# Transposed 32x32 inverse blocks by a second product on TensorE in place of a transpose on VectorE

### Which function is being tuned?

```
m     = where(strict, beta_i * kk * decay, 0)
a_mat = m + eye
sol   = triangular_solve(a_mat, rhs, lower, unit_diagonal)   # w_val, k_cd
u     = w_n - k_cd_n @ s ;  o = q_dec @ s + qk @ u ;  s = s * c_decay + k_tail^T @ u
```

### Which lines change?

For each chunk TensorE makes the transposed result as well: `pairs` and `step_z` issue a second set of 32 products, with the operands exchanged, into the other half of the same PSUM bank. VectorE then takes both halves in one instruction of 512 columns (the mask, the added unit and the subtraction), and the transposes on VectorE are gone. The constants get a second 32-column mask.

```diff
-        pair32 = consts[:, CPAIR:CPAIR + 32]
+        pair32 = consts[:, CPAIR:CPAIR + 64].rearrange("p (a j) -> p a j", a=2)
...
             def first_blocks(c):
                 v.wait_ge(s("dl_z"), c + 1)
-                upper = TU[c][:, HALF:2 * HALF]
-                link(v.tensor_tensor(heads32(upper), heads32(bank(4 - 2 * c)[:, 0:HALF]), pair32.unsqueeze(1).to_broadcast([P, H, 32]),
-                                     ALU.mult))
-                link(v.tensor_tensor(heads32(upper), heads32(upper), unit32.unsqueeze(1).to_broadcast([P, H, 32]), ALU.add))
-                v.transpose(TU[c][:, 0:HALF], upper).then_inc(s("dl_tu"), 1)
+                tu = TU[c].rearrange("p (a x j) -> p a x j", a=2, j=32)
+                link(v.tensor_tensor(tu, bank(4 - 2 * c).rearrange("p (a x j) -> p a x j", a=2, j=32),
+                                     pair32.unsqueeze(2).to_broadcast([P, 2, H, 32]), ALU.mult))
+                v.tensor_tensor(heads32(TU[c]), heads32(TU[c]), unit32.unsqueeze(1).to_broadcast([P, 2 * H, 32]), ALU.add)\
+                    .then_inc(s("dl_tu"), 1)
...
             def new_blocks(lv, c):
                 v.wait_ge(s("dl_tu"), 2 * (lv - 1) + c + 1)
                 v.wait_ge(s("dl_z"), 2 * lv + c + 1)
-                lower, upper = TU[c][:, 0:HALF], TU[c][:, HALF:2 * HALF]
-                whole = v.tensor_tensor(lower, lower, bank(4 - 2 * c)[:, 0:HALF], ALU.subtract)
-                if lv < LV - 1:
-                    whole.then_inc(s("dl_tu"), 1)
-                    v.wait_ge(s("dl_tu"), 2 * lv + c + 1)
-                    v.transpose(upper, lower)
-                else:
-                    link(whole)
-                    v.transpose(upper, lower).then_inc(s("dl_tu"), 1)
+                v.tensor_tensor(TU[c], TU[c], bank(4 - 2 * c), ALU.subtract).then_inc(s("dl_tu"), 1)
...
             def pairs(c):
                 pe.wait_ge(s("dl_mt"), c + 1)
-                blocks32(bank(4 - 2 * c)[:, 0:HALF], own, key_block(c)).then_inc(s("dl_z"), 1)
+                blocks32(bank(4 - 2 * c)[:, 0:HALF], key_block(c), own)
+                blocks32(bank(4 - 2 * c)[:, HALF:2 * HALF], own, key_block(c)).then_inc(s("dl_z"), 1)
...
             def step_z(lv, c):
                 pe.wait_ge(s("dl_ym"), 2 * (lv - 1) + c + 1)
-                blocks32(bank(4 - 2 * c)[:, 0:HALF], block_of(TU[c], HALF), block_of(Y32[c])).then_inc(s("dl_z"), 1)
+                blocks32(bank(4 - 2 * c)[:, 0:HALF], block_of(TU[c], HALF), block_of(Y32[c]))
+                blocks32(bank(4 - 2 * c)[:, HALF:2 * HALF], block_of(Y32[c]), block_of(TU[c], HALF)).then_inc(s("dl_z"), 1)
```

More of the change, by code:

```diff
@@ L103 @@
 CPAIR = CLVL + LV * 32
-CUNIT = CPAIR + 32
+CUNIT = CPAIR + 64
 CIOTA = CUNIT + 32
@@ L2570 @@
     lvl = [step_mask(f32, q32, lv) for lv in range(LV)]
-    lvl += [-1.0 * step_mask(q32, f32, 0), q32 == f32]
+    lvl += [-1.0 * step_mask(f32, q32, 0), -1.0 * step_mask(q32, f32, 0), q32 == f32]
     tie = (np.arange(E)[None, :] < np.arange(E)[:, None]).reshape(1, -1)
```

### What did one profiled run look like?

How to read it: one execution, slowest core, us unless ns; L and a number is a source line. 1 busy time by engine, 2 the same in 40 slices (tenths; PEclk the granted TensorE clock), 3 DMA queues, 4 the chain that set the end, 5 groups by cost and what they waited for, 6 DMA issues and landing times.

```text
span 1530.7 us, 34516 instructions
## 1 busy us (share of the span) xinstructions
PE 1486.4 (97%) x15319; PEld 867.2 (57%) x15319; DVE 526.8 (34%) x880; ACT 350.1 (23%) x601; POOL 83.5 (5%) x136
## 2 busy tenths in 40 slices
PE   8999987899999999999999999999999999999998
PEld 8989875799999999833333333333333333333332
DVE  6767854466665577411101101101101101111114
ACT  6566543344443453300000000000000000000001
POOL 0011124000000000020000000000000000000010
PEclk9999996899999999999999999999999999999999
DMA  6778631355454575999999999999999999999993
GB/s 258 294 273 279 224 126 57 118 190 188 171 188 155 201 298 213 359 399 418 419 402 420 418 399 420 410 409 420 401 419 419 402 419 419 398 419 419 418 419 144
DMA packets 78058, 490.80 MB, mean 321 GB/s; under 512 B 9304, under 2 KB 9560, under 8 KB 53216
## 3 DMA queue, kind: packets, MB, share of 16 engines
q1 hardware_dynamic: 70000, 460.43, 75.6%
q0 software_dynamic: 7920, 28.25, 5.2%
HBM read 464.72 MB, written 23.92 MB: 319 GB/s over the span
## 4 chain that ended last, share of the span: by engine, by line
PE 89%; DVE 4%; ACT 3%; DMA 1%; issue 1%; SPq 0%; DVEq 0%; ACTq 0%
PE PP L2467 38%; PE PP L1844 23%; PE PP L2477 19%; DVE dlo L382 2%; ACT dhi L376 1%; DMA ring<-in_mkv 1%; PE PP L2080 1%; PE PP L2145 1%; PE PP L2069 1%; PE PP L1962 1%; PE PP L1946 0%; PE PP L2350 0%; PE PP L1938 0%; PE PP L1924 0%; DVE ring L1225 0%
## 5 line engine op out<-in xcount | busy, mean ns | idle before, releaser
L2467 PE MATMUL PP<-ring,gen 128*32 128x448 f32 x6144 | 578.8, 539 | 1.2 <-DVE gen L1698 1.2
L2467 PEld LDWEIGHTS PP<-ring,gen 128*32 128x32 f32 x6144 | 199.6, 110 | 379.6 <-issue 377.9
L2477 PE MATMUL PP<-ring,gen 128*32 128x512 f32 x2688 | 289.9, 592 | 0.0
L1844 PE MATMUL PP<-uh,dhi 128*128 128x264 f32 x736 | 213.2, 290 | 2.8 <-DVE dlo L382 2.0
L1844 PE MATMUL PP<-ul,dhi 128*128 128x264 f32 x736 | 208.8, 284 | 0.0
L1844 PE MATMUL PP<-uh,dlo 128*128 128x264 f32 x736 | 208.7, 284 | 0.0
L382 DVE TENSOR_TENSOR dlo<-ring,dhi 128x2048 fp32r<-128x2048 f32 (+2 forms) x85 | 175.5, 2065 | 93.6 <-ACT dhi L376 93.3
L1782 DVE TENSOR_TENSOR gen<-ubuf,PP 128x448 f32<-128x448 f32 x48 | 26.9, 617 | 516.6 <-PE PP L2467 516.6
L1028 ACT ACTIVATE ubuf<-PP 128x448 f32<-128x448 f32 x48 | 22.6, 545 | 780.2 <-PE PP L2467 780.2
L2477 PEld LDWEIGHTS PP<-ring,gen 128*32 128x32 f32 x2688 | 87.3, 110 | 199.9 <-issue 199.9
L376 ACT ACTIVATE dhi<-ring 128x2048 fp32r<-128x2048 f32 (+2 forms) x85 | 147.1, 1730 | 107.1 <-PE PP L1844 80.5
(11 more groups left out here) (474 smaller groups left out, 1331.7 us busy)
## 6 DMA issues: line engine op xcount, KB each, us to landing
ring<-in_w_up SPq DMA_DIRECT2D x256, 896.0 KB, 20.7
ring<-in_w_down SPq DMA_DIRECT2D x112, 1024.0 KB, 21.1
ring<-in_wi SPq DMA_DIRECT2D x22, 1024.0 KB, 4.9
ring<-in_a_in SPq DMA_DIRECT2D x18, 1024.0 KB, 7.0
ring<-in_wo SPq DMA_DIRECT2D x16, 704.0 KB, 4.2
slot_rows<-ring POOLq DMA_DIRECT2D x25, 384.0 KB, 4.8
ring<-in_mkv SPq DMA_DIRECT2D x8, 1024.0 KB, 5.1
ring<-in_kc SPq DMA_DIRECT2D x8, 1024.0 KB, 9.0
```

The lines of the kernel that those rows point to most:

```text
L1844: mm = pe.matmul(out, lhs[l], rhs[r], start=first and i == 0, stop=last and i == 2)
L2467: mm = pe.matmul(bank((c // KD % 2) * SG + g)[SL * q:SL * (q + 1), 0:FQ], xs[:, at_:at_ + SL], w[:, q * FQ:(q + 1) * FQ], start=(k == 0), ...
L2477: return pe.matmul(out[SL * quarter:SL * (quarter + 1), :], hT[:, at_:at_ + SL], w[:, k * D + h * 512:k * D + (h + 1) * 512], start=(j == ...
```

### How long did it take before?

| | |
|---|---|
| median of 3 runs | 1532.44 us (1531.72 to 1533.86) |
| profiled execution | 1532.44 us, span 1530.7 us |
| PE (matmul) | 1486.4 us busy, 97%, 15319 matmul records |
| PEld (weight load) | 867.2 us busy, 15319 records |
| DVE (VectorE) | 526.8 us busy, 34% |
| chain that ended last | PE 89%, DVE 4%, ACT 3%, DMA 1%, issue 1% |
| line 2080 (the 32x32 products) on PE | 1152 matmul records, 203.6 to 244.6 us; idle before PE and PEld of it by "issue": 15.2 us, 14 times |

### Did it help?

The edit cost 1.3% of the run time.

The changed kernel takes 1552.75 us (median, 1550.82 to 1553.54), beside 1533.15 us for the kernel before on the same chip: a ratio of 1.0128, 95% interval 1.0112 to 1.0144, or 19.6 us slower. Its profiled execution took 1555.09 us, with a span of 1553.3 us.

The account below looks back on a forecast made before the run. The prediction took TensorE's chain, held by its instruction supply, as the bound: five added packets, 16.5 us, less some 3 absorbed by slower packets, summed to +13.6 us, so 1546 us, range 1539.5 to 1551.

Parts of the forecast that it names:

- passed a delay in this stretch on whole to the end: Between about 204 and 245 us: later weights and products are paced from TensorE's finish, so any delay reaches the end whole.
- VectorE's gains and losses are nearly even: VectorE in the inversion: ten transposes gone save 4.5 us, wider subtractions and mask steps cost about 3.2 us more.
- A floor of some 3.3 us per 128 pairs: TensorE's tiny products: instruction supply allows 128 matmul-and-load pairs per some 3.3 us; 640 added pairs cost 16.5 us.
- Slower packets between absorb some 3 us: TensorE between about 204 and 245 us: slower packets containing 128-wide work take up some 3 of the added 16.5 us.
- instructions arrive in time and only the 6.5 us are paid: Rival for TensorE's added products: only their 10 ns per record is paid, 6.5 us, giving 1539 us; chance 0.2.
- idle time takes up the added products: Strongest way to faster: TensorE's 7.1 us idle absorbs all added products, shorter VectorE chain brings 1529 us; faster 0.03.

### Why the direction was right and the size too small

**Main cause.** In the delta rule TensorE runs sets of 32x32 products so short that their instructions don't arrive in time. Its instructions come in packets of 128 matmul records with their loads, and here each stop of TensorE ends 1.2 to 1.6 us after one has landed. The change adds 640 matmul records with as many loads, five packets, to a stretch that was already stopped by this. With these records alone added, and VectorE untouched, the kernel took 1554.04 us against 1532.41; with 2 columns in each instead of 32 still 1555.19; with as much or more TensorE time in 60 wide records 1540.95; with the 640 records spread over the dense feed-forward layer 1545.09. Of these only dense tiny records cost 21 us or more.

**Where the 21 us lie.** From the first 32x32 product to the first read of the result behind the last level, the stretch grew from 44.5 us (203.57 to 248.10) to 65.9 us (204.93 to 270.80). Each of these rows gives a window, its length and then TensorE's busy time in it, before and then after:

```profile
203.57:248.10 44.53, 35.22 (x1438) 29.55 (x1437) 25.01 (x64) 15.38 (x47) 11.61 (x19) 0.88 0.15 53
```

```profile
204.93:270.80 65.87, 47.90 (x2078) 40.33 (x2077) 24.35 (x54) 15.79 (x49) 12.30 (x20) 0.79 0.11 37
```

Stops by "issue" grew from 7.1 to 18.0 us, 10.9. TensorE's other idle time here, 2.2 us (1.0 waiting for VectorE, 1.2 behind its last product), is gone. Its busy time grew by 12.7 us: 6.5 are the records' own pitch, 640 at 10 ns, and 5.1 lie in products that the change leaves alone, since TensorE's clock stood at the lower of its two levels for more of the stretch. The 1.1 left over fit the tiny products that ran at the lower level, where 128 of them took 1.93 us in place of 1.3; this was not taken apart. The prediction passed a delay in this stretch on whole to the end, and that held: between the two profiled executions the span grew by 22.6 us, and of that some 21.3 arose in this stretch and 1.4 ahead of it.

**"VectorE's gains and losses are nearly even": borne out within a few us.** Ten transposes went and twelve operations became wider, and with TensorE's part alone the ratio was 1.0146 against 1.0128, intervals overlapping.

**"A floor of some 3.3 us per 128 pairs": right in kind, low in size.** Between stops the trace of the changed kernel shows 3.46 and 3.74 us, and so did the spacings from which the 3.3 was read. The added stops and pitch, 10.9 and 6.5 us, make 17.4 for the five packets, 3.5 each, not 16.5. That the stops are the arrival of packets is shown by the packets' own times. What makes a packet take this long was not tried.

The Trainium skill (Runtime: NRT & Kernel Launch, "Instruction fetch mechanics") says that a sequencer refills in blocks of 256 instructions while it runs the current one, and that crossing a block is mostly hidden. The block size agrees with the trace (128 loads and 128 matmuls between stops). The hiding holds in the dense layer, where 128 records last about 10 us or more, and not here, where 128 tiny records last 1.3 us and the next start comes after 3.5; here the measurement decides.

**"Slower packets between absorb some 3 us": wrong, and this is the step that failed.** The sum came to 13.6 us (five packets, 16.5, less some 3) and the range ended at 1551; the kernel took 1552.75. Slack in packets with 128-wide work was expected to take up part of the added time. On balance nothing was: the added 17.4 us of stops and pitch are five packets at 3.5 each, the full price, though the longest stop (3.64 us, before at most 2.4) has a packet in it that came late. An early packet did not bring the ones behind it forward: one that landed at 242.90, beside wide products, lay unused until about 245.8 by the count of records, the next started only at 246.49, and stops went on, up to 248.81 and 252.54. And the wide products got slower. The granted clock fell behind the stops (1.00 from 230 to 235 us, then 0.63 and 0.50), and three groups of them went from 7.6 to 9.3 us, from 4.7 to 6.5 and from 4.5 to 6.1. In place of 3 us off, they put 5.1 on, a term that the sum didn't have. That the thin work between the stops lowers the clock is read from their order in time, and from the groups being slow too in the two kernels that had the added records alone, with 32 and with 2 columns, and as many stops (9.1, 5.8 and 6.4 us; 9.3, 6.3 and 6.4); it was not tried by itself.

**The rival, "instructions arrive in time and only the 6.5 us are paid": wrong.** The stops grew by 10.9 us, each ending soon after a packet had landed.

**The way to faster, "idle time takes up the added products": wrong.** Of the 7.1 us every stop was a wait for a packet of instructions. More instructions lengthened it.

### What carries over to other kernels?

When a busy engine shows stops by "issue", count its instructions between two restarts: a constant count that ignores the program's structure points to the supply of instructions, and the times of the instruction queue's packets in the trace settle it. Then work must be priced by instructions and not by columns or busy time. Moving work from VectorE to TensorE as many tiny products is dear in such a stretch: here they cost 21.6 us, where more TensorE time in few wide products cost 8.5. Stops with little work between them also came with a lower clock for what runs behind them; with wide work in the gaps, stops of 6.1 us in all left it at its upper level.

### What did the runs show of the hardware that was not expected?

TensorE's instructions came one packet at a time. In the stretch of the delta rule of the kernels before and after and of all four experiments, the 49 stops by "issue" ended 1.2 to 1.6 us after a packet had landed, and the packets took 0.9 to 1.5 us each.

A product's columns had no effect on the total where records are this dense: 32 and 2 columns gave 1554.04 and 1555.19 us. Adding 60 wide records in place of the 640 tiny ones kept the granted clock at 1.00 from 220 to 250 us, where before it was 0.73 from 225 to 230 and 0.59 from 230 to 235. The three unchanged groups took 5.9, 4.4 and 4.5 us in that kernel, 2.0 less in all than before (7.6, 4.7 and 4.5).
